# Second norm's factor multiplied into the gate product and into the down projection's sum; squares summed on VectorE

## The chip, the cores and the metric

The program runs on the eight cores of one Trainium2 chip. Every core executes the same instructions; the token positions are dealt out to the cores. A core has a matrix engine (TensorE, PE in the profile), VectorE (DVE), ScalarE (ACT), GpSimd (POOL) and SyncE (SP), which issues most transfers. The metric is device time in microseconds of the slowest core, from the first to the last instruction and what the runtime adds around it. Three runs of the kernel before are known: median 1120.71 us, 1120.42 to 1177.14.

## The reference

One layer of a streaming encoder for 2048 prompt tokens and 32 new ones, of width 1024: a normed input projection, forgetting attention and gated linear attention, an output projection, a gated feed-forward of inner width 2816, and a final norm. The change lies in the last lines:

```python
def _rmsnorm(x, g):
    y = x * rsqrt(mean(square(x)) + EPS)
    return y * g

y_p = y_p + _merge(fox_o, gla_o, gr, gla_norm_g, w_out)          # output projection
h   = _rmsnorm(y_p, norm2_g)                                     # second norm
y_p = y_p + (silu(h @ w_gate) * (h @ w_up)) @ w_down             # feed-forward
y   = _rmsnorm(y_p, final_norm_g)                                # final norm
```

The factor 1/sqrt(mean square + EPS) of a norm is one number for each token. The same is done for the 32 new tokens. All is float32.

## The kernel before

Three stages follow one another: `project` (to about 470 us), `attend` (to about 860) and `merge_and_ffn`, which holds the change. In the last stage a core owns 260 tokens. Activations lie with features on the 128 partitions and tokens along the row, so a block of 128 features is one `128x260` operand. `x2` holds the residual stream in 8 blocks, `h2` the normed activations, `a2` the 22 blocks of the feed-forward's inner activations.

A float32 product is made of three passes over rounded parts: an operand is split into a rounded high part (HI) and the difference to it (LO), and HI*HI, HI*LO and LO*HI are added up in PSUM. Activations are split so once (`m2`, `h2`, `a2`), and weights tile by tile.

The work is a list of 68 tiles (`TILES`): 8 of the output projection (`out`), 22 pairs of a gate and an up tile, and 8 pairs of down tiles. A tile of the first two kinds is 8 blocks deep (24 matmuls), one of down 11 (33 matmuls); a down pair adds up in one PSUM bank. Weights arrive in a ring of 6 raw tiles; ScalarE rounds a tile (`high_w`, line 1728), which must wait until the tile 4 places ahead is done; the difference is made on GpSimd for even tiles and on VectorE for odd ones (line 1686). Gate tiles are even and up tiles odd. Products go to six PSUM banks in turn; the banks 6 and 7 take the sums of squares.

Each engine has its own program, written out in order, with semaphores between them.

- In the projection, VectorE adds a tile to `x2` (line 1800), ScalarE squares the block (line 1739), and TensorE adds the squares over the partitions with a matrix of ones (`total`, line 1867), one block behind the products.
- Then ScalarE takes the root (line 1732), VectorE its reciprocal (line 1784, `inv_n`), VectorE scales the blocks by it and by the norm's weights (line 1780), ScalarE rounds them (line 1753) and VectorE takes the difference (line 1807).
- In the gate and up loop, ScalarE reads the gate's bank for a sigmoid (line 1758), VectorE multiplies the gate by it (line 1812) and the up tile by that (line 1818, `act_in`), ScalarE rounds `act_in` of the cycle before (line 1762) and VectorE takes its difference (line 1789, `a`).
- In the down loop VectorE adds each pair's sum to `x2` (line 1823), ScalarE squares it, and TensorE sums the squares, one pair behind.
- At the end come the root, the reciprocal, eight scalings on VectorE (line 1780) and eight stores from SyncE's queue (line 1709).

Of the kernel before, what the change touches and what calls it, by code (L numbers as in the profile page):

```python
# [16 lines left out]
F32 = mybir.dt.float32  # L17
# [7 lines left out]
P = 128  # L25
# [1603 lines left out]
FBANKS = 6  # L1629
N_GATE, N_DOWN = KD, KD + 2 * NF  # L1630


def merge_and_ffn(nc, d):
    with ExitStack() as ctx:  # L1634
# [12 lines left out]
        rms = sb("rms_n", [P, 2, OWN])  # L1647
        inv = sb("inv_n", [P, 2, OWN])
        sg = sb("sg_n", [P, 2, OWN])
        act_in = sb("act_in", [P, 2, OWN])  # L1650
        a2 = sb("a2", [P, 2, NF, OWN], F32R)
# [7 lines left out]
            sem("m_hi"), sem("m_lo"), sem("added"), sem("squared_n"), sem("totaled_n"), sem("rooted_n"), sem("inverted_n"))  # L1659
        scaled, h_hi, h_lo = sem("scaled_n"), sem("h_hi_n"), sem("h_lo_n")  # L1660
        sig, silu, a_made, a_hi, a_lo = sem("sig_n"), sem("silu"), sem("a_made"), sem("a_hi"), sem("a_lo")
        y_added, y_scaled, y_stored = sem("y_added"), sem("y_scaled"), d["y_stored"]
        block = ctx.enter_context(nc.Block())
# [25 lines left out]
        def _(sp):  # L1689
# [15 lines left out]
            for t in range(RAW, NTILE):  # L1705
                load(t)
            for k in range(KD):
                sp.wait_ge(y_scaled, k + 1)
                sp.dma_start(d["yT"][k * P:(k + 1) * P, :], y[:, k]).then_inc(y_stored, 16)
            sp.wait_ge(y_stored, 16 * KD)  # L1710

        @block.gpsimd
        def _(pool):
            pool.memset(ones[:], 1.0).then_inc(filled, 1)
            pool.memset(eps[:], EPS).then_inc(filled, 1)
            for t in range(0, NTILE, 2):
                subtract_high(pool, t).then_inc(w_lo_even, 1)

        @block.scalar
        def _(act):  # L1720
# [13 lines left out]
            def square(i):  # L1734
                k = i % KD
                act.wait_ge(added if i < KD else y_added, k + 1)
                if i >= KD:
                    act.wait_ge(h_lo, KD)
                act.activation(sq[:, k], (x2 if i < KD else y)[:, k], ACT.Square).then_inc(squared, 1)  # L1739
# [5 lines left out]
            for t in range(1, SPLIT):  # L1745
                high_w(t)
            for t in range(KD):
                high_w(t + SPLIT)
                square(t)
            root(0)  # L1750
            for k in range(KD):
                act.wait_ge(scaled, k + 1)
                act.activation(h2[:, HI, k], sq[:, k], ACT.Copy).then_inc(h_hi, 1)
            for n in range(NF):
                act.wait_ge(tile_done, gate_tile(n) + 1)
                if n >= 2:
                    act.wait_ge(silu, n - 1)
                act.activation(sg[:, n % 2], bank(gate_tile(n)), ACT.Sigmoid).then_inc(sig, 1)
                high_w(gate_tile(n) + SPLIT)
                if n:  # L1760
                    act.wait_ge(a_made, n)
                    act.activation(a2[:, HI, n - 1], act_in[:, (n - 1) % 2], ACT.Copy).then_inc(a_hi, 1)  # L1762
                high_w(gate_tile(n) + 1 + SPLIT)
            act.wait_ge(a_made, NF)
            act.activation(a2[:, HI, NF - 1], act_in[:, (NF - 1) % 2], ACT.Copy).then_inc(a_hi, 1)
            for n in range(KD):
                for i in range(2):
                    if down_tile(n, i) + SPLIT < NTILE:
                        high_w(down_tile(n, i) + SPLIT)
                square(KD + n)  # L1770
            root(1)

        @block.vector
        def _(dve):
# [3 lines left out]

            def scale(k, i, src, g, out):
                return dve.scalar_tensor_tensor(out=out[:, k], in0=src[:, k], scalar=g[:, k:k + 1], in1=inv[:, i], op0=ALU.mult, op1=ALU.mult)  # L1780

# [12 lines left out]
            for t in range(SPLIT):  # L1794
                low_w(t)
            dve.wait_ge(x_in, 16)
            for t in range(KD):
# [3 lines left out]
            dve.wait_ge(c_in, 32)  # L1801
            invert(0)
            for k in range(KD):
                scale(k, 0, x2, g2, sq).then_inc(scaled, 1)
                if k:
                    dve.wait_ge(h_hi, k)
                    dve.tensor_tensor(h2[:, LO, k - 1], sq[:, k - 1], h2[:, HI, k - 1].bitcast(F32), ALU.subtract).then_inc(h_lo, 1)  # L1807
            dve.wait_ge(h_hi, KD)
            dve.tensor_tensor(h2[:, LO, KD - 1], sq[:, KD - 1], h2[:, HI, KD - 1].bitcast(F32), ALU.subtract).then_inc(h_lo, 1)
# [15 lines left out]
            for k in range(KD):  # L1825
                scale(k, 1, y, gf, y).then_inc(y_scaled, 1)

        @block.tensor
        def _(pe):
            pe.wait_ge(filled, 2)  # L1830

            def free_bank(t):
# [30 lines left out]

            def total(i, k):

                pe.wait_ge(squared, i * KD + k + 1)
                last = pe.matmul(ps[:, FBANKS + i, 0:OWN], ones[:], sq[:, k], start=k == 0, stop=k == KD - 1)  # L1867
                if k == KD - 1:
                    last.then_inc(totaled, 1)

            for t in range(KD):
                product(t)
                if t:
                    total(0, t - 1)
            total(0, KD - 1)
            for t in range(N_GATE, NTILE):
                product(t)
                if t >= down_tile(1, 1) and TILES[t][2] == 1:
                    total(1, TILES[t][1] - 1)
            total(1, KD - 1)  # L1880

# [120 lines left out]
```

## Time and profile before

| what | value |
|---|---|
| median of three runs | 1120.71 us |
| profiled execution | 1125.54 us |
| its span on the slowest core (core 7) | 1124.0 us |
| spans of the eight cores | 1106.4 to 1124.0 us |
| TensorE busy | 936.1 us (83%) |
| VectorE, ScalarE, GpSimd busy | 498.2, 355.0, 244.0 us |
| mean granted TensorE clock, core 7 | 0.870 |

The spans count from each core's first instruction. The profiled execution is one run, 4.8 us above the median of the others, so a comparison within the trace stands on its own. The page's share of busy time is an average over three stages that have different limits; for a change in the last stage only that stage's rows count. A matmul of 128x260 appears with 0.28 us, but the next one starts about 0.12 us after it; pitches, not durations, tell TensorE's speed.

### The profile page before, as it was taken

To read this page: it belongs to the slowest core of one execution; us is meant where nothing else is said; L and a number is where in the kernel's file an instruction comes from. 1 tells how busy PE (TensorE), PEld (TensorE's weight loads), DVE (VectorE), ACT (ScalarE), POOL (GpSimd) and SP (SyncE) were. 2 spreads that over 40 slices of the span, in tenths; PEclk is the share of its full clock that TensorE was granted. 3 is DMA by queue.
4 is the path that set the end of the run, shared out by engine and by line. 5 is a ranking of instruction groups with operands and counts; after the bars stand their busy time and mean duration, and the time that the engine had idled before them with its cause. 6 is when DMAs were issued, how large, how long until landed. Compare 5 with 4: busy or idle time off the path is not lost. (4 is left out here: it accounts for less than half of the span.)

```text
span 1124.0 us, 16095 instructions; the slowest of 8 cores (1106.4 to 1124.0 us)
## 1 busy us (share of the span) xinstructions
PE 936.1 (83%) x5528; PEld 774.4 (69%) x5528; DVE 498.2 (44%) x798; ACT 355.0 (32%) x580; POOL 244.0 (22%) x117
## 2 busy tenths in 40 slices
PE   0699998999999999704589788988893879999995
PEld 0697686677678678701257576766673869999995
DVE  2831563542640371025665435344412457777422
ACT  2522221401421431120333434233311544444431
POOL 2440021200110120133222122222000414444440
PEclk9999999999999999955686689676665889999998
DMA  9113314213213524198963545620004626556611
GB/s 291 59 31 95 118 58 150 66 68 140 85 68 104 178 76 142 46 224 194 254 176 111 122 102 143 215 48 20 20 1 133 252 83 195 174 183 225 210 54 39
DMA packets 60975, 139.18 MB, mean 124 GB/s; under 512 B 10304, under 2 KB 29520, under 8 KB 55984
## 3 DMA queue, kind: packets, MB, share of 16 engines
q1 hardware_dynamic: 58432, 127.48, 38.0%
q10 hardware_dynamic: 2464, 10.66, 3.0%
q8 instruction: 47, 0.77, 0.3%
q14 instruction: 32, 0.26, 0.1%
HBM read 108.77 MB, written 29.35 MB: 123 GB/s over the span
## 5 line engine op out<-in xcount | busy, mean ns | idle before, releaser
L1860 PE MATMUL ps_ffn<-h,wsp_n 128*128 128x260 f32 x1056 | 130.3, 286 | 4.7 <-DVE h L1807 4.6
L1860 PEld LDWEIGHTS ps_ffn<-h,wsp_n 128*128 128x128 f32 x1056 | 129.6, 190 | 5.9 <-issue 5.8
L697 PE MATMUL ps_project<-h_high,w_high 128*128 128x512 f32 (+2 forms) x320 | 118.7, 371 | 2.0 <-POOL h_low L385 2.0
L1686 POOL TENSOR_TENSOR wsp_n<-wraw_n,wsp_n 128x1024 fp32r<-128x1024 f32 (+1 forms) x34 | 88.0, 2587 | 144.2 <-ACT wsp_n L1728 144.2
L697 PE MATMUL ps_project<-h_high,w_low 128*128 128x512 f32 (+2 forms) x320 | 117.2, 366 | 0.0
L697 PE MATMUL ps_project<-h_low,w_high 128*128 128x512 f32 (+2 forms) x320 | 116.8, 365 | 0.0
L1035 POOL TENSOR_TENSOR kx<-kx,kr 128x1024 f32<-128x1024 f32 (+1 forms) x27 | 61.5, 2283 | 223.9 <-ACT kx L1088 223.9
L697 PE MATMUL ps_project<-w_high,h_high 128*128 128x512 f32 (+1 forms) x272 | 107.1, 394 | 0.0
L385 POOL TENSOR_TENSOR h_low<-x_raw,h_high 128x2048 fp32r<-128x2048 f32 (+2 forms) x10 | 42.5, 4249 | 295.6 <-ACT h_high L425 295.6
L697 PE MATMUL ps_project<-w_low,h_high 128*128 128x512 f32 (+1 forms) x272 | 106.0, 390 | 0.0
L697 PE MATMUL ps_project<-w_high,h_low 128*128 128x512 f32 (+1 forms) x272 | 106.0, 390 | 0.0
L1728 ACT ACTIVATE wsp_n<-wraw_n 128x1024 fp32r<-128x1024 f32 (+1 forms) x68 | 76.9, 1133 | 52.5 <-PE ps_ffn L1860 52.3
L1435 PE MATMUL ps_attend<-ka,qa 128*128 128x512 f32 x48 | 29.7, 619 | 56.9 <-DVE qb L1170 34.3
L697 PEld LDWEIGHTS ps_project<-h_high,w_high 128*128 128x128 f32 x320 | 68.2, 213 | 10.9 <-issue 2.5
L697 PEld LDWEIGHTS ps_project<-h_low,w_high 128*128 128x128 f32 x320 | 68.4, 214 | 8.0
L697 PEld LDWEIGHTS ps_project<-h_high,w_low 128*128 128x128 f32 x320 | 68.0, 213 | 8.1
L1686 DVE TENSOR_TENSOR wsp_n<-wraw_n,wsp_n 128x1024 fp32r<-128x1024 f32 (+1 forms) x34 | 45.6, 1345 | 53.3 <-ACT wsp_n L1728 53.3
L1467 PE MATMUL ps_attend<-pt,va 128*64 128x256 f32 (+15 forms) x256 | 55.7, 362 | 15.9 <-DVE ot L1196 15.9
L1860 PE MATMUL ps_ffn<-a,wsp_n 128*128 128x260 f32 x528 | 65.7, 285 | 0.0
L1860 PEld LDWEIGHTS ps_ffn<-a,wsp_n 128*128 128x128 f32 x528 | 64.3, 188 | 0.4
L697 PEld LDWEIGHTS ps_project<-w_high,h_high 128*128 128x128 f32 (+1 forms) x272 | 49.8, 183 | 17.7 <-issue 6.1
L1789 DVE TENSOR_TENSOR a<-act_in,a 128x260 fp32r<-128x260 f32 x22 | 52.8, 2398 | 18.0 <-ACT a L1762 17.1
(196 smaller groups left out, 1537.7 us busy)
## 6 DMA issues: line engine op xcount, KB each, us to landing
w_raw<-in_w_in SPq DMA_DIRECT2D x24, 512.0 KB, 12.5
wraw_n<-in_w_gate SPq DMA_DIRECT2D x22, 512.0 KB, 3.5
wraw_n<-in_w_up SPq DMA_DIRECT2D x22, 512.0 KB, 5.0
wraw_n<-in_w_down SPq DMA_DIRECT2D x16, 704.0 KB, 4.7
x_raw<-in_x_all ACTq DMA_DIRECT2D x8, 1024.0 KB, 8.9
cache<-in_cache_k SPq DMA_DIRECT2D x8, 1024.0 KB, 13.5
cache<-in_cache_v SPq DMA_DIRECT2D x8, 1024.0 KB, 6.9
out_new_kT<-stage SPq DMA_DIRECT2D x16, 256.0 KB, 3.3
```

The costliest lines, as they stand in the source:

```text
L385: pool.tensor_tensor(xs_view(i, h_ring[LO]), xs_view(i, x_raw), xs_view(i, h_high).bitcast(F32), ALU.subtract).then_inc(h_lo, 1)
L697: last = pe.matmul(out, lhs, rhs, start=k == 0 and m == 0, stop=k == KD - 1 and m == 2)
L1035: pool.tensor_tensor(x, x, kr[:, b:b + 1, :, 0:n].to_broadcast([P, 2, 2, n]), ALU.mult).then_inc(kx_step, 1)
L1435: pe.matmul(out, qa[:, b, rows], ka[:, b, cols], start=True, stop=False)
L1467: last = pe.matmul(ps[0:HD, B_FO, first:OP], va[:, (h // 2) % 2, key, (h % 2) * HD:(h % 2 + 1) * HD], pt[:, m % 2, base + first:base + OP] ...
L1686: return e.tensor_tensor(wsp[:, t % SPLIT, LO, 0:k], wraw[:, t % RAW, 0:k], wsp[:, t % SPLIT, HI, 0:k].bitcast(F32), ALU.subtract)
L1728: act.activation(wsp[:, t % SPLIT, HI, 0:k], wraw[:, t % RAW, 0:k], ACT.Copy).then_inc(w_hi, 1)
L1789: dve.tensor_tensor(a2[:, LO, n], act_in[:, n % 2], a2[:, HI, n].bitcast(F32), ALU.subtract).then_inc(a_lo, 1)
L1860: last = pe.matmul(bank(t), wsp[:, t % SPLIT, w, k], rhs, start=i == 0 and k == 0 and m == 0, stop=(kind != "down" or i == 1) and k == dep ...
```

## The change

The second norm's factor no longer goes into `h2`. `h2` now holds `x2` times the norm's weights: ScalarE rounds it as soon as a block of `x2` is there, inside the projection's loop, and VectorE takes the difference (`low_h`). The gate product is multiplied by the factor on VectorE (`zz_n`), the sigmoid reads that, VectorE multiplies the two, and the up product (not scaled) by the result. So `act_in` lacks the factor of the up product, and the down sum is multiplied by it once (`yd_n`) ahead of the addition of `x2`.

The squares of blocks 0 to 6 are added up on VectorE (`sum_squares`), and TensorE sums over the partitions twice, once for that sum and once for the last block; the two stand behind the first gate tile, and in the down loop around the last tile. In the final scaling VectorE makes five blocks in one step each; for the other three ScalarE multiplies by the norm's weights within the down loop, GpSimd multiplies by the factor, and ScalarE issues their stores. A root of a dummy value stands on ScalarE between the gate and the down loop.

The core of the diff (declarations are left out):

```diff
@@ gpsimd
             for t in range(0, NTILE, 2):
                 subtract_high(pool, t).then_inc(w_lo_even, 1)
+            pool.wait_ge(inverted, 2)
+            for k in range(ON_DVE, KD):
+                pool.wait_ge(y_weighted, k - ON_DVE + 1)
+                pool.tensor_tensor(y[:, k], y[:, k], inv[:, 1], ALU.mult).then_inc(y_scaled_pool, 1)
@@ scalar
+            act.wait_ge(c_in, 32)
             for t in range(KD):
                 high_w(t + SPLIT)
+                act.wait_ge(added, t + 1)
+                act.activation(h2[:, HI, t], x2[:, t], ACT.Copy, scale=g2[:, t:t + 1]).then_inc(h_hi, 1)
                 square(t)
             root(0)
-            for k in range(KD):
-                act.wait_ge(scaled, k + 1)
-                act.activation(h2[:, HI, k], sq[:, k], ACT.Copy).then_inc(h_hi, 1)
             for n in range(NF):
-                act.wait_ge(tile_done, gate_tile(n) + 1)
+                act.wait_ge(z_made, n + 1)
                 if n >= 2:
                     act.wait_ge(silu, n - 1)
-                act.activation(sg[:, n % 2], bank(gate_tile(n)), ACT.Sigmoid).then_inc(sig, 1)
+                act.activation(sg[:, n % 2], zz[:, n % 2], ACT.Sigmoid).then_inc(sig, 1)
                 high_w(gate_tile(n) + SPLIT)
...
+            act.activation(warm[:], eps[:], ACT.Sqrt)
             for n in range(KD):
...
                 square(KD + n)
+                if n >= ON_DVE:
+                    act.wait_ge(squared, KD + n + 1)
+                    act.activation(y[:, n], y[:, n], ACT.Copy, scale=gf[:, n:n + 1]).then_inc(y_weighted, 1)
             root(1)
+            for k in range(ON_DVE, KD):
+                act.wait_ge(y_scaled_pool, k - ON_DVE + 1)
+                act.dma_start(d["yT"][k * P:(k + 1) * P, :], y[:, k]).then_inc(y_stored, 16)
@@ vector
+            def sum_squares(i, k):
+                dve.wait_ge(squared, KD * i + k + 1)
...
+                dve.tensor_tensor(sq[:, 0], sq[:, 0], sq[:, k], ALU.add).then_inc(sq_sum, 1)
+            def low_h(k):
+                dve.wait_ge(h_hi, k + 1)
+                dve.scalar_tensor_tensor(out=h2[:, LO, k], in0=x2[:, k], scalar=g2[:, k:k + 1], in1=h2[:, HI, k].bitcast(F32),
+                                         op0=ALU.mult, op1=ALU.subtract).then_inc(h_lo, 1)
...
             for n in range(NF):
-                dve.wait_ge(sig, n + 1)
-                dve.tensor_tensor(sg[:, n % 2], bank(gate_tile(n)), sg[:, n % 2], ALU.mult).then_inc(silu, 1)
+                dve.wait_ge(tile_done, gate_tile(n) + 1)
+                if n == 0:
+                    invert(0)
+                dve.tensor_tensor(zz[:, n % 2], bank(gate_tile(n)), inv[:, 0], ALU.mult).then_inc(z_made, 1)
                 if n:
                     low_a(n - 1)
                 low_w(gate_tile(n) + 1 + SPLIT)
+                dve.wait_ge(sig, n + 1)
+                dve.wait_ge(z_made, n + 1)
+                dve.tensor_tensor(zz[:, n % 2], zz[:, n % 2], sg[:, n % 2], ALU.mult).then_inc(silu, 1)
+                dve.wait_ge(silu, n + 1)
                 dve.wait_ge(tile_done, gate_tile(n) + 2)
-                dve.wait_ge(silu, n + 1)
-                dve.tensor_tensor(act_in[:, n % 2], bank(gate_tile(n) + 1), sg[:, n % 2], ALU.mult).then_inc(a_made, 1)
+                dve.tensor_tensor(act_in[:, n % 2], bank(gate_tile(n) + 1), zz[:, n % 2], ALU.mult).then_inc(a_made, 1)
             low_a(NF - 1)
             for n in range(KD):
                 low_w(down_tile(n, 1) + SPLIT)
+                if n > 1:
+                    sum_squares(1, n - 1)
                 dve.wait_ge(tile_done, down_tile(n, 1) + 1)
...
-                dve.tensor_tensor(y[:, n], bank(down_tile(n, 1)), x2[:, n], ALU.add).then_inc(y_added, 1)
+                dve.tensor_tensor(yd[:], bank(down_tile(n, 1)), inv[:, 0], ALU.mult).then_inc(y_down, 1)
+                dve.wait_ge(y_down, n + 1)
+                dve.tensor_tensor(y[:, n], yd[:], x2[:, n], ALU.add).then_inc(y_added, 1)
             invert(1)
-            for k in range(KD):
-                scale(k, 1, y, gf, y).then_inc(y_scaled, 1)
+            for k in range(ON_DVE):
+                dve.scalar_tensor_tensor(out=y[:, k], in0=y[:, k], scalar=gf[:, k:k + 1], in1=inv[:, 1],
+                                         op0=ALU.mult, op1=ALU.mult).then_inc(y_scaled, 1)
@@ tensor
-                    pe.wait_ge(a_made if up else silu, f + 1)
+                    pe.wait_ge(a_made if up else z_made, f + 1)
```

The order on VectorE in one cycle of the gate and up loop (`wsp_n` is the weight difference, `a` the difference of the inner activation of the cycle before, `zz_n` the scaled gate) was:

```order
L1812 TENSOR_TENSOR sg_n<-ps_ffn,sg_n 128x260
L1789 TENSOR_TENSOR a<-act_in,a 128x260
L1686 TENSOR_TENSOR wsp_n<-wraw_n,wsp_n 128x1024
L1818 TENSOR_TENSOR act_in<-ps_ffn,sg_n 128x260
L1812 TENSOR_TENSOR sg_n<-ps_ffn,sg_n 128x260
```

and is now:

```order
L1837 TENSOR_TENSOR zz_n<-ps_ffn,inv_n 128x260
L1815 TENSOR_TENSOR a<-act_in,a 128x260
L1692 TENSOR_TENSOR wsp_n<-wraw_n,wsp_n 128x1024
L1843 TENSOR_TENSOR zz_n<-zz_n,sg_n 128x260
L1846 TENSOR_TENSOR act_in<-ps_ffn,zz_n 128x260
L1837 TENSOR_TENSOR zz_n<-ps_ffn,inv_n 128x260
```

The product with the sigmoid stood first in the cycle; now the scaled gate stands there, and the product with the sigmoid has moved behind the weight difference.

TensorE's order from the last projection tile to the down tiles (`m`, `h` and `a` are the activations of the projection, of gate and up, and of down; `sq_n` with `ones_n` is a sum over the partitions) was:

```order
L1867 MATMUL ps_ffn<-sq_n,ones_n 128x260
L1860 MATMUL ps_ffn<-m,wsp_n 128x260 x24
L1867 MATMUL ps_ffn<-sq_n,ones_n 128x260 x2
L1860 MATMUL ps_ffn<-h,wsp_n 128x260 x1056
L1860 MATMUL ps_ffn<-a,wsp_n 128x260 x132
L1867 MATMUL ps_ffn<-sq_n,ones_n 128x260
L1860 MATMUL ps_ffn<-a,wsp_n 128x260 x66
```

and the whole stage is now:

```order
L1895 MATMUL ps_ffn<-m,wsp_n 128x260 x192
L1895 MATMUL ps_ffn<-h,wsp_n 128x260 x24
L1906 MATMUL ps_ffn<-sq_n,ones_n 128x260
L1903 MATMUL ps_ffn<-sq_n,ones_n 128x260
L1895 MATMUL ps_ffn<-h,wsp_n 128x260 x1032
L1895 MATMUL ps_ffn<-a,wsp_n 128x260 x495
L1906 MATMUL ps_ffn<-sq_n,ones_n 128x260
L1895 MATMUL ps_ffn<-a,wsp_n 128x260 x33
L1903 MATMUL ps_ffn<-sq_n,ones_n 128x260
```

Sixteen sums between tiles became four, two of them behind the first gate tile.

VectorE's order around the last projection tile (`x` is the addition to `x2`, `h` the difference of `h2`) was:

```order
L1686 TENSOR_TENSOR wsp_n<-wraw_n,wsp_n 128x1024
L1800 TENSOR_TENSOR x<-ps_ffn,x 128x260
L1784 RECIPROCAL inv_n<-rms_n 128x260
L1780 SCALAR_TENSOR_TENSOR sq_n<-x,g,inv_n 128x260 x2
L1807 TENSOR_TENSOR h<-sq_n,h 128x260
```

and is now:

```order
L1692 TENSOR_TENSOR wsp_n<-wraw_n,wsp_n 128x1024
L1827 TENSOR_TENSOR x<-ps_ffn,x 128x260
L1805 SCALAR_TENSOR_TENSOR h<-x,g,h 128x260
L1801 TENSOR_TENSOR sq_n<-sq_n 128x260
L1805 SCALAR_TENSOR_TENSOR h<-x,g,h 128x260
L1810 RECIPROCAL inv_n<-rms_n 128x260
L1837 TENSOR_TENSOR zz_n<-ps_ffn,inv_n 128x260
```

The differences of `h2` now stand ahead of the reciprocal, and the eight scalings ahead of them are gone.

## Rows read from the trace of the kernel before

**Rows 1.** Busy by stage, core 7: stretch, length, busy time (instructions) by engine, granted clock, DMA.
```profile
880.00:909.00 29.00, 25.29 (x186) 23.39 (x184) 9.28 (x14) 11.50 (x16) 9.57 (x4) 0.97 0.56 190
909.00:919.00 10.00, 5.33 (x22) 4.56 (x21) 7.96 (x17) 3.83 (x9) 0.00 (x0) 0.56 0.09 34
919.00:1044.00 125.00, 124.95 (x1034) 124.98 (x1035) 91.12 (x85) 60.50 (x87) 51.61 (x22) 1.00 0.57 184
1044.00:1110.00 66.00, 66.00 (x542) 65.64 (x541) 17.61 (x17) 21.11 (x21) 21.88 (x7) 1.00 0.32 101
```

**Rows 2.** Chain of waits in the output projection: start us, length us, what.
```profile
890.65 1.07 ACT wsp_n L1728
...
894.03 0.68 PE ps_ffn L1867 x2
894.71 2.89 PE ps_ffn L1860 x24
...
897.68 1.07 ACT wsp_n L1728
```

**Rows 3.** Chain of waits from the last projection tile to the gate tiles.
```profile
904.74 1.07 ACT wsp_n L1728
...
909.42 0.49 ACT rms_n L1732
...
910.00 1.79 DVE inv_n L1784
...
913.91 4.41 PE ps_ffn L1860 x18
...
919.05 141.11 PE ps_ffn L1860 x1167
```

**Rows 4.** Timeline, one gate and up cycle: start, length, instruction, idle before it.
```profile
931.37 0.39 ACT L1758 ACTIVATE sg_n<-ps_ffn 128x260 f32<-128x260 f32 x1 [1.89 <-PE ps_ffn L1860]
931.65 1.05 ACT L1728 ACTIVATE wsp_n<-wraw_n 128x1024 fp32r<-128x1024 f32 x1
931.86 0.43 DVE L1812 TENSOR_TENSOR sg_n<-ps_ffn,sg_n 128x260 f32<-128x260 f32 x1 [0.69 <-ACT sg_n L1758]
...
932.85 2.39 POOL L1686 TENSOR_TENSOR wsp_n<-wraw_n,wsp_n 128x1024 fp32r<-128x1024 f32 x1 [3.44 <-ACT wsp_n L1728]
933.11 2.41 DVE L1789 TENSOR_TENSOR a<-act_in,a 128x260 fp32r<-128x260 f32 x1 [0.82 <-ACT a L1762]
...
935.45 1.21 DVE L1686 TENSOR_TENSOR wsp_n<-wraw_n,wsp_n 128x1024 fp32r<-128x1024 f32 x1
936.59 0.41 DVE L1818 TENSOR_TENSOR act_in<-ps_ffn,sg_n 128x260 f32<-128x260 f32 x1
```

**Rows 5.** Line 1789 (the difference a): duration ns minimum/median/maximum, start range.
```profile
L1789 DVE TENSOR_TENSOR a<-act_in,a x22: 430/2412/3241, 927.3 to 1049.6; 128x260 fp32r<-128x260 f32 x22
```

**Rows 6.** Timeline at the turn from gate and up to down.
```profile
1043.37 3.22 POOL L1686 TENSOR_TENSOR wsp_n<-wraw_n,wsp_n 128x1408 fp32r<-128x1408 f32 x1 [2.59 <-ACT wsp_n L1728]
...
1052.34 1.39 ACT L1728 ACTIVATE wsp_n<-wraw_n 128x1408 fp32r<-128x1408 f32 x1 [1.52 <-PE ps_ffn L1860]
```

**Rows 7.** Timeline of the tail after the last matmul.
```profile
1112.36 1.28 ACT L1732 ACT_TABLE_LOAD   x1 [0.90 <-PE ps_ffn L1867]
...
1116.12 3.29 DVE L1780 SCALAR_TENSOR_TENSOR mraw<-mraw,gf,inv_n 128x260 f32<-128x260 f32 x8
1116.68 3.90 SPq L1709 DMA_DIRECT2D out_yT<-mraw  x8
```

**Rows 8.** Chain of waits in the down projection: one sum, one pair.
```profile
1060.16 0.44 PE ps_ffn L1867 x2
1060.60 7.93 PE ps_ffn L1860 x66
```

**Rows 9.** Groups by shape, GpSimd: mean ns of one after busy us.
```profile
L1035 POOL TENSOR_TENSOR kx<-kx,kr 128x128 f32<-128x128 f32 x3 | 1.7, 587 | 17.4 <-ACT kx L1088 17.4
L385 POOL TENSOR_TENSOR h_low<-x_raw,h_high 128x256 fp32r<-128x256 f32 x1 | 1.1, 1071 | 1.8 <-ACT h_high L425 1.8
```

More of the change, by code:

```diff
@@ L1630 @@
 N_GATE, N_DOWN = KD, KD + 2 * NF
+ON_DVE = 5
 def merge_and_ffn(nc, d):
@@ L1648, in merge_and_ffn @@
         inv = sb("inv_n", [P, 2, OWN])
+        zz = sb("zz_n", [P, 2, OWN])
         sg = sb("sg_n", [P, 2, OWN])
+        yd = sb("yd_n", [P, OWN])
+        warm = sb("warm_n", [P, 1])
         act_in = sb("act_in", [P, 2, OWN])
@@ L1659, in merge_and_ffn @@
             sem("m_hi"), sem("m_lo"), sem("added"), sem("squared_n"), sem("totaled_n"), sem("rooted_n"), sem("inverted_n"))
-        scaled, h_hi, h_lo = sem("scaled_n"), sem("h_hi_n"), sem("h_lo_n")
-        sig, silu, a_made, a_hi, a_lo = sem("sig_n"), sem("silu"), sem("a_made"), sem("a_hi"), sem("a_lo")
-        y_added, y_scaled, y_stored = sem("y_added"), sem("y_scaled"), d["y_stored"]
+        h_hi, h_lo, sq_sum = sem("h_hi_n"), sem("h_lo_n"), sem("sq_sum")
+        z_made, sig, silu, a_made, a_hi, a_lo, y_down = (
+            sem("z_made"), sem("sig_n"), sem("silu"), sem("a_made"), sem("a_hi"), sem("a_lo"), sem("y_down"))
+        y_added, y_weighted, y_scaled, y_scaled_pool, y_stored = (
+            sem("y_added"), sem("y_weighted"), sem("y_scaled"), sem("y_scaled_pool"), d["y_stored"])
         block = ctx.enter_context(nc.Block())
@@ L1737, in square @@
                 if i >= KD:
-                    act.wait_ge(h_lo, KD)
+                    act.wait_ge(totaled, 1)
                 act.activation(sq[:, k], (x2 if i < KD else y)[:, k], ACT.Square).then_inc(squared, 1)
@@ L1796, in _ @@
             dve.wait_ge(x_in, 16)
+            dve.wait_ge(c_in, 32)
             for t in range(KD):
@@ L1800, in _ @@
                 dve.tensor_tensor(x2[:, t], bank(t), x2[:, t], ALU.add).then_inc(added, 1)
[L1801 to L1809, printed above, removed]
+                if t:
+                    low_h(t - 1)
+                if t > 1:
+                    sum_squares(0, t - 1)
+            low_h(KD - 1)
             for n in range(NF):
-                dve.wait_ge(sig, n + 1)
-                dve.tensor_tensor(sg[:, n % 2], bank(gate_tile(n)), sg[:, n % 2], ALU.mult).then_inc(silu, 1)
+                dve.wait_ge(tile_done, gate_tile(n) + 1)
+                if n == 0:
+                    invert(0)
+                dve.tensor_tensor(zz[:, n % 2], bank(gate_tile(n)), inv[:, 0], ALU.mult).then_inc(z_made, 1)
                 if n:
@@ L1821, in _ @@
                 low_w(down_tile(n, 1) + SPLIT)
+                if n > 1:
+                    sum_squares(1, n - 1)
                 dve.wait_ge(tile_done, down_tile(n, 1) + 1)
-                dve.tensor_tensor(y[:, n], bank(down_tile(n, 1)), x2[:, n], ALU.add).then_inc(y_added, 1)
+                if n:
+                    dve.wait_ge(y_added, n)
+                dve.tensor_tensor(yd[:], bank(down_tile(n, 1)), inv[:, 0], ALU.mult).then_inc(y_down, 1)
+                dve.wait_ge(y_down, n + 1)
+                dve.tensor_tensor(y[:, n], yd[:], x2[:, n], ALU.add).then_inc(y_added, 1)
             invert(1)
-            for k in range(KD):
-                scale(k, 1, y, gf, y).then_inc(y_scaled, 1)
+            for k in range(ON_DVE):
+                dve.scalar_tensor_tensor(out=y[:, k], in0=y[:, k], scalar=gf[:, k:k + 1], in1=inv[:, 1],
+                                         op0=ALU.mult, op1=ALU.mult).then_inc(y_scaled, 1)
         @block.tensor
@@ L1862, in product, with total @@
                 last.then_inc(tile_done, 1)
[L1864 to L1871, printed above, removed]
+            def total(i, last):
+                if last:
+                    pe.wait_ge(squared, KD * (i + 1))
+                    pe.matmul(ps[:, FBANKS + i, 0:OWN], ones[:], sq[:, KD - 1], start=False, stop=True).then_inc(totaled, 1)
+                else:
+                    pe.wait_ge(sq_sum, (KD - 2) * (i + 1))
+                    pe.matmul(ps[:, FBANKS + i, 0:OWN], ones[:], sq[:, 0], start=True, stop=False)
+            for t in range(N_GATE + 1):
                 product(t)
[L1873 to L1876, printed above, removed]
+            total(0, False)
+            total(0, True)
+            for t in range(N_GATE + 1, NTILE - 1):
                 product(t)
-                if t >= down_tile(1, 1) and TILES[t][2] == 1:
-                    total(1, TILES[t][1] - 1)
-            total(1, KD - 1)
+            total(1, False)
+            product(NTILE - 1)
+            total(1, True)
 SCRATCH = {
```

4 lines of the change are left out of this document (2 added, 2 removed).

## The prediction, made before the changed kernel ran

> **What bounds the kernel now.** I read four views. The table by stage comes first, to see which engine is full where. The chain of waits says what ends last in each piece. The timeline gives the pitch of each engine there, and the groups by line give durations. The change lies wholly in the last stage, from 862 us on. The stages ahead keep their instructions, so only this part can move.
>
> The stage falls into four pieces. In the output projection the matmuls are not the bound: the chain goes round once per two tiles, weight rounding, addition, square, sum over partitions, product, and the pitch is 897.68 - 890.65 = 7.03 us, of which one tile's 24 matmuls are 2.89 [rows 2]. Then comes a hole. The rounding that follows the last projection tile starts at 904.74, the first gate tile's first matmul at 913.91, the second tile (the first up tile) at 919.05; between lie the last sums, the root, a 1.79 us reciprocal and the scaling [rows 3]. Matmuls just after it run at 4.41/18 = 0.245 us each, against 141.11/1167 = 0.121 later, and the granted clock of 909 to 919 is 0.56, mostly 1.2 of its two levels 1.2 and 2.4 GHz [rows 1, 3]. From 919 to 1110 TensorE is never idle [rows 1]: a pair of gate and up tile is 48 x 0.121 = 5.80 us, and nothing else there sets the pace. The tail after the last matmul is a serial chain [rows 7].
>
> **The change, part by part.** *Projection.* The eight sums over partitions leave the loop, and with them the wait for the square. ScalarE adds eight scaled roundings and VectorE eight differences and six additions of squares. Per pair of tiles VectorE then has 1.2 + 6 x 0.45 = 3.9 us, ScalarE 2 x 1.07 + 4 x 0.42 = 3.8; TensorE's 5.80 covers both, so they cost nothing (uncovered: up to 1.3 a pair). The pitch becomes 5.80: three pairs, -3.7. The loop now also waits for the norm weights, queued right behind the input rows that its first addition needs anyway: 0 to +1, I take 0.
>
> *Hole.* Before, from the end of the last projection tile (904.65) to the second tile's start is 14.4 us [rows 3]. Now the rounding of h needs no factor. After the last projection tile: weight rounding 0.09 + 1.07; VectorE's weight difference 0.10 and 1.14 to the next step; there the addition, the h difference and the addition of squares 0.35 + 0.40 + 0.34 from start to start, and the last h difference 0.48; hand-over 0.14, the last eighth of the first gate tile 0.36, two sums 0.88. That adds to 5.35, so -9.0. The second tile starts 12.7 earlier, at about 906.3.
>
> *Gate and up loop.* This is where it is given back. Before, VectorE's four steps of a cycle hang on ScalarE's sigmoid, which reads PSUM and waits for TensorE alone; ScalarE can run ahead of VectorE. Now the sigmoid reads z, VectorE makes z only after the previous product, and that product waits for the previous sigmoid: a closed ring with no slot to run ahead. Round it with the pitches of [rows 4]: z 0.43 + 0.10 (as the other PSUM products of that shape); sigmoid to weight rounding 931.65 - 931.37 = 0.28; rounding to GpSimd's difference 1.20; GpSimd to VectorE's weight difference 935.45 - 932.85 = 2.60; that to the next step 1.14; sigmoid product 0.43 + 0.10 (it now precedes its successor directly); up product to next z 0.34. Sum **6.62 us against 5.80**. The 2.60 is the heart: VectorE's small difference `a` starts 0.26 after GpSimd's and takes 2.41, where the shortest one takes 0.43 [rows 4, 5]. It is held until GpSimd ends, in nearly all 22 cycles (the median is 2412 ns) [rows 5]. Nothing in the new order moves it: on ScalarE rounding still precedes the rounding of `a`, so GpSimd still starts first. TensorE follows, since the next gate tile's weights come from that same GpSimd step.
> The ring starts with the first factor: 906.3 + 0.25, root 0.59, reciprocal 1.89, hand-over 0.10: z at 909.1. The first cycle carries the 1.28 us table load and a held difference: 7.5, so 916.6. Nineteen cycles: +125.8. Two with down weights have a GpSimd step of 3.22 instead of 2.39 [rows 4, 6], and rounding and VectorE's difference are longer by the same 1408/1024: 8.2 each. Then the last `a`, rounded and subtracted, 1.0, and the last eleventh of the second down tile 0.5: about 1060.3. Before, that tile ended at 1052.3, just ahead of the step that waited for it [rows 6]. **+8.0**, the 12.7 included; TensorE's lead is used up after some fifteen cycles.
>
> *Clock at the turn to down.* TensorE waits there for the last two `a`, about 1.3 and 3.0 us. Before, the like idle ahead of the gates was followed by the low clock [rows 1, 3]. Half of ten microseconds is 5, none is 0: I take +2.
>
> *Down.* Seven sums of 0.44 stand between its tiles, one is left [rows 8]: -2.6. The squares' additions, one product by the factor and the wait between it and the addition lie beside 7.93 us of matmuls per pair [rows 8]; the left sum waits for a chain of 2.1 us behind the tile before last, covered by a 3.97 us tile. The early root table (1.28 us on ScalarE) precedes weights needed some 3 us later: nothing.
>
> *Tail.* +0.53 for the added product, -1.29 for the table load that is no longer there [rows 7]. The eight scalings took 3.29 and their stores 3.90 from one queue [rows 7], the last issue some 0.6 behind. Now five lie on VectorE at 0.40 apart and three on GpSimd. No row has GpSimd's product at 260 columns: 0.59 at 128 and 1.07 at 256, a single one [rows 9], are the ends; the two sizes of the weight step, 2.39 and 3.22 for 384 columns more [rows 4, 6], give 0.74, and I take that. By [rows 4] a VectorE step with two SBUF operands doesn't run beside GpSimd's, so they alternate: 5 x 0.40 + 3 x 0.74 + 0.1 = 4.3, +1.0, and two queues give the 0.6 back. Tail -0.4; side by side it would be -2.3, with GpSimd's upper end +0.6.
> The Trainium skill (SBUF — State Buffer, "Who interferes with whom") says that a VectorE instruction with two SBUF inputs and a GpSimd instruction that reads SBUF exclude each other for the whole instruction, whoever starts first. By that rule the split scaling alternates, tail -0.4; without it -2.3. The held `a` of 2.41 us agrees with it.
>
> **Sum:** +8.0 + 2 - 2.6 - 0.4 = +7. The profiled execution has 1125.5 us (span 1124.0); +7 gives 1132.5. The median of the runs, 1120.7, is 4.8 below the profiled one, and against it the forecast is **1128**. Its own range: clock -2 to +3, tail -1.9 to +1, 0.1 us a cycle either way for 21 cycles, 1 for the first pieces: 1121 to 1135.
>
> **The rivals.** *TensorE stays the bound* (the other side: faster). If `a` isn't held, the ring is 6.62 - 2.60 + 1.22 = 5.24 (VectorE's weight step then waits for ScalarE's second rounding alone), under 5.80. Then -12.7 - 2.6 - 0.4 = -15.7: 1105. It decides at a ring of 5.80, that is a hold shorter by 0.8. For it: z and the product of the sigmoid stand elsewhere in the cycle, so the phase of GpSimd may shift. Against it: the order on ScalarE that makes GpSimd first is unchanged. Chance 0.12.
>
> *The clock falls in the gate loop* (slower still). The ring leaves TensorE idle 0.8 us in each 6.6. Against it: from 880 to 909 TensorE was busy 25.29 of 29 us, 0.87 as in the ring (5.80 of 6.62), and the granted clock was 0.97 [rows 1]. For it: idle in one piece per cycle, and the hole's fall. Matmuls at 0.245 us use up the 0.8 of slack first: if half the time were low, a pair would take 48 x 0.183 = 8.8, or +2.2 x 21 = +46: 1174; if a seventh were low, the slack eats it. Something between, +10 to +46. Chance 0.13, half of it beyond +22.
> The Trainium skill (TensorE: Matmul & The Clock Gate, "A second HAM failure mode: psum-queue depth-cycling") says that short idles between groups of matmuls can make the clock swing. By it the time would lie in that rival's span; the loop before has no idle, so no row shows it for this loop.
>
> *The table load isn't saved* (the change doesn't do what it says): a later function could call for another table. The early load is followed by copies and squares alone, which ran under either table before. +1.3, inside the main range, chance 0.05, in the forecast's.
>
> **How the numbers follow.** Forecast 0.75 (1121 to 1135), faster rival 0.12, clock rival 0.13. The range 1112 to 1140 takes the forecast whole, the start of the clock rival and cases in which the hold shrinks partly. Two per cent of 1121 is 22 us, about what a measurement of this kernel tells from no change: the largest gain I can find is 16, so faster by over 2% gets 0.02; slower 0.06; within 0.92.
>
> **What would show it.** In the changed profile: (1) the projection's pitch 5.8 a pair; (2) the first up tile about 12.7 earlier; (3) VectorE's z, the product with the sigmoid and the up product in a period of 6.6, `a` still at 2.4, TensorE idle about 0.8 a pair, waiting for GpSimd's weights; (4) idles of 1 and 3 us ahead of the second down tile's end; (5) no sums between down tiles; (6) no table load behind the last sum, and scalings on VectorE stretched to about 0.9 beside GpSimd's. The forecast is wrong if the period in (3) is 5.8, or if the granted clock between 919 and 1044 falls below 1.00.

## The result, and the profile after

The changed kernel takes **1137.49 us** (median of five runs, 1130.87 to 1202.36) against 1120.71 (1119.15 to 1177.14) for the kernel before on the same chip. The ratio is **1.012, 95% interval 1.008 to 1.016**: 13 us slower, 9 to 18 by the interval. In the run of 1202.36 us the granted clock of one die was about 0.80 instead of 0.89; the ratio leaves such runs out. The profiled execution took 1137.49 us; its slowest core is core 1, with a span of 1135.8.

Since cores enter the last stage at different times, all lengths of the stage below count from its first weight rounding to the end of the core's span. Before, the mean over eight cores is 252.6 us (253.3 on core 7, whose rows stand ahead of the prediction); after, it is 263.3 (261.0 on core 1): **+10.7**. A second profile of each kernel, told of below, gives 253.0 and 262.5. That this stage alone accounts for most of the loss agrees with the interval.

Of the page, the busy time and share of the span by engine:

```profile
PE 937.0 (82%) x5504; PEld 774.1 (68%) x5504; DVE 519.9 (46%) x829; ACT 353.4 (31%) x584; POOL 249.3 (22%) x120
```

VectorE is busy for 519.9 us instead of 498.2, the others for nearly the same time as before; the stage tells more. Busy by stretch, core 1: length, then busy time (instructions) of TensorE, its weight loads, VectorE, ScalarE and GpSimd, then granted clock, DMA share, GB/s. The four stretches are the projection, the gate and up loop, its last two cycles with the turn, and the down loop.

```profile
879.00:908.00 29.00, 27.93 (x210) 27.73 (x210) 16.75 (x33) 15.95 (x26) 14.75 (x5) 0.91 0.66 223
...
923.00:1048.00 125.00, 111.41 (x889) 108.14 (x889) 86.97 (x92) 48.34 (x73) 44.99 (x19) 1.00 0.49 161
1048.00:1067.00 19.00, 14.46 (x106) 14.11 (x105) 13.06 (x14) 7.79 (x10) 6.41 (x2) 0.91 0.58 192
1067.00:1123.00 56.00, 56.00 (x466) 55.94 (x466) 28.59 (x26) 19.88 (x23) 19.38 (x6) 1.00 0.27 90
```

Where [rows 1] had 124.95 of 125 us of TensorE, there are now 111.41: 13.6 us of idle time at full clock. The waits of TensorE from 920 to 1070 name what it waits for (total, times, longest):

```profile
PE ps_ffn L1895 <- POOL wsp_n L1692: 13.6, 19, 0.8
PE ps_ffn L1895 <- DVE a L1815: 4.5, 2, 2.6
```

The difference `a` in all 22 cycles (minimum/median/maximum in ns, range of starts) is as before [rows 5]:

```profile
L1815 DVE TENSOR_TENSOR a<-act_in,a x22: 429/2398/3247, 923.0 to 1066.3; 128x260 fp32r<-128x260 f32 x22
```

One cycle of the gate and up loop in the timeline (start, length, instruction, idle before it), to be held against [rows 4]:

```profile
968.00 0.43 DVE L1837 TENSOR_TENSOR zz_n<-ps_ffn,inv_n 128x260 f32<-128x260 f32 x1
968.57 0.42 ACT L1768 ACTIVATE sg_n<-zz_n 128x260 f32<-128x260 f32 x1 [4.23 <-DVE zz_n L1837]
968.90 1.04 ACT L1738 ACTIVATE wsp_n<-wraw_n 128x1024 fp32r<-128x1024 f32 x1
970.09 2.39 POOL L1692 TENSOR_TENSOR wsp_n<-wraw_n,wsp_n 128x1024 fp32r<-128x1024 f32 x1 [4.48 <-ACT wsp_n L1738]
970.35 2.40 DVE L1815 TENSOR_TENSOR a<-act_in,a 128x260 fp32r<-128x260 f32 x1 [1.93 <-ACT a L1772]
972.68 1.21 DVE L1692 TENSOR_TENSOR wsp_n<-wraw_n,wsp_n 128x1024 fp32r<-128x1024 f32 x1
972.73 5.53 PE L1895 MATMUL ps_ffn<-h,wsp_n 128*128 128x260 f32 x44 [0.83 <-POOL wsp_n L1692]
973.82 0.42 DVE L1843 TENSOR_TENSOR zz_n<-zz_n,sg_n 128x260 f32<-128x260 f32 x1
974.40 0.43 DVE L1846 TENSOR_TENSOR act_in<-ps_ffn,zz_n 128x260 f32<-128x260 f32 x1 [0.17 <-DVE zz_n L1843]
974.75 0.42 DVE L1837 TENSOR_TENSOR zz_n<-ps_ffn,inv_n 128x260 f32<-128x260 f32 x1
```

The ring can be read off from start to start: scaled gate to sigmoid 0.57, to ScalarE's weight rounding 0.33, to GpSimd's difference 1.19, to VectorE's weight difference 2.59, to the product with the sigmoid 1.14, to the up product 0.58, to the next scaled gate 0.35: **6.75 us**, and that is the period. TensorE needs 5.80 for a pair and sits idle until the GpSimd difference has ended: 0.83 in this cycle, and 0.70 to 0.83 in 18 of the 19 waits above. (The record of a matmul is longer than its pitch, so the idle time shown is a little less than 6.75 - 5.80 = 0.95.) ScalarE sat idle for 4.23 us until the scaled gate came, where in [rows 4] it waited for TensorE.

The chain of waits at the start and at the end of the stage (start, length, what):

```profile
878.87 25.91 PE ps_ffn L1895 x192
...
909.05 0.60 PE ps_ffn L1895 x3
909.64 0.44 PE ps_ffn L1906 x2
910.08 0.45 PE ps_ffn L1903 x2
...
913.08 0.44 DVE zz_n L1837
...
1066.26 0.44 DVE a L1815
...
1066.84 52.15 PE ps_ffn L1895 x432
1118.99 0.44 PE ps_ffn L1906 x2
1119.43 3.97 PE ps_ffn L1895 x33
```

The projection is now one unbroken run of matmuls. Of the hole [rows 3] the chain keeps 4.3 us of ScalarE's and VectorE's steps, from 904.78 to 909.05; TensorE makes most of the first gate tile in them and sits idle for 1.5. The down loop holds one sum instead of one per pair [rows 8].

### The profile page after: what moved, and what is told of

Same layout as the page of the kernel before. It is cut to its first block and busy times, and to the rows that moved or that the text cites. A ratio compares the mean times of both kernels' runs of the same rounds, so it can differ in the third digit from the quotient of the medians.

```text
span 1135.8 us, 16162 instructions; the slowest of 8 cores (1117.3 to 1135.8 us)
## 1 busy us (share of the span) xinstructions
PE 937.0 (82%) x5504; PEld 774.1 (68%) x5504; DVE 519.9 (46%) x829; ACT 353.4 (31%) x584; POOL 249.3 (22%) x120
## 5 line engine op out<-in xcount | busy, mean ns | idle before, releaser
L1895 PE MATMUL ps_ffn<-h,wsp_n 128*128 128x260 f32 x1056 | 132.7, 285 | 15.1 <-POOL wsp_n L1692 13.6
L1692 POOL TENSOR_TENSOR wsp_n<-wraw_n,wsp_n 128x1024 fp32r<-128x1024 f32 (+1 forms) x34 | 90.5, 2662 | 153.7 <-ACT wsp_n L1738 153.6
L1738 ACT ACTIVATE wsp_n<-wraw_n 128x1024 fp32r<-128x1024 f32 (+1 forms) x68 | 75.4, 1121 | 5.8 <-PE ps_ffn L1895 5.8
L1692 DVE TENSOR_TENSOR wsp_n<-wraw_n,wsp_n 128x1024 fp32r<-128x1024 f32 (+1 forms) x34 | 57.2, 1684 | 34.6 <-ACT wsp_n L1738 34.6
## 6 DMA issues: line engine op xcount, KB each, us to landing
w_raw<-in_w_in SPq DMA_DIRECT2D x24, 512.0 KB, 12.4
```

Of the source, the lines that this page charges most:

```text
L1692: return e.tensor_tensor(wsp[:, t % SPLIT, LO, 0:k], wraw[:, t % RAW, 0:k], wsp[:, t % SPLIT, HI, 0:k].bitcast(F32), ALU.subtract)
L1738: act.activation(wsp[:, t % SPLIT, HI, 0:k], wraw[:, t % RAW, 0:k], ACT.Copy).then_inc(w_hi, 1)
L1895: last = pe.matmul(bank(t), wsp[:, t % SPLIT, w, k], rhs, start=i == 0 and k == 0 and m == 0, stop=(kind != "down" or i == 1) and k == dep ...
```

## The experiments

**The changed kernel and the kernel before, once more.** Both without an edit.

> The changed kernel once more, beside the others on one chip. Both theories: the last stage takes about 10 us longer than before (from the first weight rounding to the end 262 to 264 us against 252.6), the gate and up cycle 6.74 us. If the part of the measured +13.8 beyond +10 belongs to the change, the ratio comes out near 1.012 again; if it is the scatter of when the slowest core enters the last stage, the ratio comes out anywhere from 1.006 to 1.014.

Measured: 1139.31 us, ratio 1.013 (1.010 to 1.017), stage 262.5 in the mean of the cores, period 6.75. So the loss is there a second time. In four profiles of the two kernels the slowest core enters the stage between 866 and 875 us, though both run the same instructions until then. This scatter goes into the time of the slowest core, and is why small differences below are read from the stage and not from one run. The mean span of the eight cores is steadier: over the runs that the ratio of this batch compares it is 1114.6 us before (14 runs) and 1124.3 after (4 runs). That is +9.7, what the stage alone has grown by.

> The kernel before once more, with a profile. The last stage (first weight rounding to the end) takes 252 to 253.5 us on every core, as in the first profile; if so, the changed kernel's +10 in that stage is no accident of one profile. The slowest core's entry into the last stage, which the change cannot reach, lies anywhere from 866 to 875 us, as in the nine profiles at hand; if it lies clearly below 866, the kernel before enters earlier, and the part of the time difference beyond the stage's +10 would lie there.

Measured: 1121.13 us, stage 252.4 to 253.4 on all cores, mean 253.0; slowest entry 866.5.

**The products first.** The product with the sigmoid and the up product move ahead of the difference `a` and the weight difference. All instructions and their number stay.

```diff
                 dve.tensor_tensor(zz[:, n % 2], bank(gate_tile(n)), inv[:, 0], ALU.mult).then_inc(z_made, 1)
-                if n:
-                    low_a(n - 1)
-                low_w(gate_tile(n) + 1 + SPLIT)
                 dve.wait_ge(sig, n + 1)
...
                 dve.tensor_tensor(act_in[:, n % 2], bank(gate_tile(n) + 1), zz[:, n % 2], ALU.mult).then_inc(a_made, 1)
+                if n:
+                    low_a(n - 1)
+                low_w(gate_tile(n) + 1 + SPLIT)
```

> The same instructions as the changed kernel; on VectorE the product with the sigmoid and the up product stand right behind z, ahead of the difference a and the weight difference. Theory A (closed ring with GpSimd's hold in it): the two products fall into time in which VectorE waits anyway, the ring is 0.57 + 0.33 + 1.18 + 2.60 + 1.14 = 5.82, the period 5.80 to 5.86, a still takes 2.4 us, and the time is 5 to 8 us under the kernel before (about 1114). Theory B (VectorE simply has too much work, one instruction more per cycle and one operand moved to SBUF): the work is the same, the period stays at 6.7 and the time at the changed kernel's (+9 to +14 us).

Measured: **1117.85 us, ratio 0.994 (0.991 to 0.997)**, stage 247.4, mean span of the cores 1108.2, period 5.825. One cycle in its timeline:

```profile
971.34 0.42 DVE L1837 TENSOR_TENSOR zz_n<-ps_ffn,inv_n 128x260 f32<-128x260 f32 x1
971.90 0.42 ACT L1768 ACTIVATE sg_n<-zz_n 128x260 f32<-128x260 f32 x1 [3.19 <-DVE zz_n L1837]
972.23 1.05 ACT L1738 ACTIVATE wsp_n<-wraw_n 128x1024 fp32r<-128x1024 f32 x1
972.50 0.43 DVE L1840 TENSOR_TENSOR zz_n<-zz_n,sg_n 128x260 f32<-128x260 f32 x1 [0.74 <-ACT sg_n L1768]
973.42 2.40 POOL L1692 TENSOR_TENSOR wsp_n<-wraw_n,wsp_n 128x1024 fp32r<-128x1024 f32 x1 [3.42 <-ACT wsp_n L1738]
973.69 2.42 DVE L1815 TENSOR_TENSOR a<-act_in,a 128x260 fp32r<-128x260 f32 x1 [0.16 <-ACT a L1772]
976.02 1.21 DVE L1692 TENSOR_TENSOR wsp_n<-wraw_n,wsp_n 128x1024 fp32r<-128x1024 f32 x1
977.16 0.42 DVE L1837 TENSOR_TENSOR zz_n<-ps_ffn,inv_n 128x260 f32<-128x260 f32 x1
```

`a` is held as long as before (2.42), and VectorE does the same work, so the amount of VectorE's work isn't the cause. What is gone from the ring is the 0.58 and the 0.35 of the two products: 0.56 + 0.33 + 1.19 + 2.60 + 1.14 = 5.82. The ring is still closed and now as long as TensorE's need. So it can't catch up, and a delay at the start stays: the second sigmoid comes 5.4 us after the first (2.2 to 3.1 in the next version), behind the table load and a weight difference of VectorE that is held for 2.57 us. At the turn TensorE still waits 4.2 us for the last `a`.

**The next scaled gate early.** On top of that, the scaled gate of the next cycle moves ahead of the weight difference; the first one, with the reciprocal, stands ahead of the loop. The diff is against the version above, and leaves the head of the loop out.

```diff
...
+                if n + 1 < NF:
+                    dve.wait_ge(tile_done, gate_tile(n + 1) + 1)
+                    dve.tensor_tensor(zz[:, (n + 1) % 2], bank(gate_tile(n + 1)), inv[:, 0], ALU.mult).then_inc(z_made, 1)
                 low_w(gate_tile(n) + 1 + SPLIT)
```

> As e1_products_first, and z of the next pair is made ahead of the weight difference, so that GpSimd's step and the held a are in the ring, but VectorE's weight difference is not. Theory A: ring 0.57 + 0.33 + 1.18 + 2.39 + 0.28 = 4.75, under TensorE's 5.80, so TensorE is the bound again: period 5.80, no idle of TensorE in the loop, no wait at the turn to down, and the gains of the other parts stay: -12.7 - 2.6 - 0.5 = about -16 us against the kernel before (1105). Theory B: period 6.7, as the changed kernel.

Measured: **1109.41 us, ratio 0.988 (0.985 to 0.991)**: this version beats both kernels. Its stage is 237.7 us, 15.1 less than the mean of the two profiles before (252.8), and the mean span of the cores falls by as much, from 1114.6 to 1099.5 (6 runs). Busy by stretch as above, TensorE alone, and part of its timeline:

```profile
923.00:1040.00 117.00, 117.00 (x971) 1.00 0.61 197
```

```profile
972.58 2.40 POOL L1692 TENSOR_TENSOR wsp_n<-wraw_n,wsp_n 128x1024 fp32r<-128x1024 f32 x1 [3.28 <-ACT wsp_n L1738]
...
973.74 1.53 DVE L1815 TENSOR_TENSOR a<-act_in,a 128x260 fp32r<-128x260 f32 x1
976.29 0.43 DVE L1847 TENSOR_TENSOR zz_n<-ps_ffn,inv_n 128x260 f32<-128x260 f32 x1 [1.03 <-PE ps_ffn L1897]
```

TensorE is never idle there, and VectorE waits for TensorE instead. `a` now starts later in the GpSimd step and is held for 1.5 us rather than 2.4; it still ends with that step, but nothing in this loop waits for it. Of the 15.7 us that the rival "TensorE stays the bound" gave for this, the stage shows 15.1, once the order lets it.

**Two cuts of the GpSimd step**, in the changed kernel's own order, for the gate tiles from the third to the last (the diffs leave the `else` branch out): GpSimd makes the difference of half of a tile's columns only, or writes zeros and reads nothing.

```diff
+                if N_GATE + SPLIT <= t < N_DOWN:
+                    pool.wait_ge(w_hi, t + 1)
+                    pool.tensor_tensor(wsp[:, t % SPLIT, LO, 0:KD // 2], wraw[:, t % RAW, 0:KD // 2], wsp[:, t % SPLIT, HI, 0:KD // 2].bitcast(F32), ALU.subtract).then_inc(w_lo_even, 1)
...
```

```diff
+                if N_GATE + SPLIT <= t < N_DOWN:
+                    pool.wait_ge(w_hi, t + 1)
+                    pool.memset(wsp[:, t % SPLIT, LO, 0:KD].bitcast(F32), 0.0).then_inc(w_lo_even, 1)
...
```

> The changed kernel's order, but from the third gate tile to the last GpSimd makes only half of the columns of its weight difference (the other half of that low part is left as it was, so that part of the product is left out). GpSimd's step then takes about 1.28 us instead of 2.39. Theory A (GpSimd's step is in the ring and the held a passes it on): a falls from 2.4 to about 1.3 us, the ring from 6.74 to 5.63, so the period is TensorE's 5.80 and the last stage 13 us or more under the kernel before's 252.6. Theory B (VectorE's own work sets the period): VectorE's instructions are the same, the period stays at 6.7.

> The changed kernel's order, but in the gate loop GpSimd writes zeros into the low part instead of taking the difference (the low part of these weights is left out): a GpSimd step that reads nothing in SBUF, about 1.0 us by the earlier memsets (0.64 at 640 columns), at the same place and overlapping a. If it is reading on both sides that excludes, a is back at 0.43 us although GpSimd runs beside it; if any GpSimd step holds VectorE's, a takes about 1.0 us. Either way the ring is under 5.80 and the period is TensorE's; theory B says 6.7.

Measured, one run each beside 1127.54 for the kernel before: 1111.43 and 1110.82 us, stages 238.5 to 243.3 and 238.4 to 241.3. The GpSimd step, `a`, and all 22 of `a` (minimum/median/maximum in ns), first with half the columns, then with zeros:

```profile
968.09 1.29 POOL L1725 TENSOR_TENSOR wsp_n<-wraw_n,wsp_n 128x512 fp32r<-128x512 f32 x1 [4.47 <-ACT wsp_n L1742]
968.36 1.31 DVE L1819 TENSOR_TENSOR a<-act_in,a 128x260 fp32r<-128x260 f32 x1 [2.04 <-ACT a L1776]
L1819 DVE TENSOR_TENSOR a<-act_in,a x22: 429/1314/3247, 917.2 to 1039.9; 128x260 fp32r<-128x260 f32 x22
```

```profile
966.20 0.96 POOL L1725 MEMSET wsp_n<- 128x1024 f32 x1 [4.95 <-ACT wsp_n L1742]
966.49 0.43 DVE L1819 TENSOR_TENSOR a<-act_in,a 128x260 fp32r<-128x260 f32 x1 [2.04 <-ACT a L1776]
L1819 DVE TENSOR_TENSOR a<-act_in,a x22: 428/430/3250, 916.8 to 1039.4; 128x260 fp32r<-128x260 f32 x22
```

`a` shrinks with the GpSimd step, 2.40 to 1.31, and is not held at all beside one that only writes, though that one runs for 0.96 us across the whole of `a`. So it isn't GpSimd's being busy that holds `a`, which reads two operands from SBUF; it is held beside a GpSimd step that reads from SBUF too, and not beside one that only writes. That agrees with the Trainium skill (SBUF — State Buffer, "Who interferes with whom"), which names reading by GpSimd as the condition. In both the ring falls under 5.80 (with half the columns the median from scaled gate to scaled gate is 5.66) and TensorE is the bound again: busy without a gap from 940 to 1030, here with half the columns (TensorE alone, columns as above).

```profile
940.00:1030.00 90.00, 90.00 (x747) 1.00 0.61 192
```

The stages, 240.6 and 239.6 in the mean, are 12 and 13 us under the kernel before; with half the columns 13 or more was expected. The steps for the down tiles were left whole, `a` is held beside them for 3.25 us, and TensorE waits at the turn for 2.4 and 2.1 us.

**All eight final scalings on VectorE** (`ON_DVE = 8`, in the changed kernel). ScalarE's three products by the norm's weights go too, and all stores are issued from SyncE's queue.

> All eight final scalings on VectorE, none on GpSimd, all stores from SyncE's queue; the rest as the changed kernel. Theory A (VectorE's step with two SBUF operands and GpSimd's exclude each other): each scaling is back at 0.48 us, 0.40 apart, the eight take 3.3 us against the 3.5 of the split, and the stores of one queue lag by up to 0.7: the end lies -0.2 to +0.7 us from the changed kernel's. Rival: the split runs side by side and is worth 1.5 us or more, then the end comes 1.5 us or more later.

Measured: 1136.35 us, ratio 1.013 (1.009 to 1.016), beside 1.013 for the changed kernel in the same batch: no difference in the time. The tails, first of the changed kernel (core 1), then of this one (core 2):

```profile
1126.59 1.78 DVE L1810 RECIPROCAL inv_n<-rms_n 128x260 f32<-128x260 f32 x1 [2.06 <-ACT rms_n L1742]
1128.47 3.51 DVE L1860 SCALAR_TENSOR_TENSOR mraw<-mraw,gf,inv_n 128x260 f32<-128x260 f32 x5
1128.57 2.73 POOL L1727 TENSOR_TENSOR mraw<-mraw,inv_n 128x260 f32<-128x260 f32 x3 [17.40 <-DVE inv_n L1810]
```

```profile
1106.43 1.78 DVE L1810 RECIPROCAL inv_n<-rms_n 128x260 f32<-128x260 f32 x1 [2.06 <-ACT rms_n L1742]
1108.31 3.29 DVE L1860 SCALAR_TENSOR_TENSOR mraw<-mraw,gf,inv_n 128x260 f32<-128x260 f32 x8
```

Five scalings beside three on GpSimd take 3.51 us, eight on VectorE alone 3.29: the split makes the arithmetic 0.2 longer. VectorE's five steps start 0.41, 0.88, 0.88 and 0.88 apart, so each of the three GpSimd products adds 0.47 to a step: the two engines alternate. With the stores from two queues the split gives that back: from the reciprocal's start to the end of the span it is 9.4 in the mean over 14 cores of the changed kernel's two profiles against 9.5 over six cores here, each without two cores whose last stores ended some 3 us later. (On these two cores of this run, 0 and 1, the granted clock was also 0.81 through the down loop, and their stages of 272 and 273 us are no measure of the edit; the other six have 261.5 to 264.0.) A difference of 0.1 is below what the timed runs tell.

**No early root**, in the version with the early scaled gate.

```diff
-            act.activation(warm[:], eps[:], ACT.Sqrt)
```

> e5_next_z_early without the root of a dummy value ahead of the down loop. If that root is what brings the table early, a table load of 1.28 us stands between the last sum and the root again and the tail is 1.3 us longer (from the last addition to the reciprocal 3.8 instead of 2.5 us), with nothing else moved. Rival: the load is hidden anyway or occurs elsewhere, the tail stays.

Measured: 1115.13 us in a single run, where the scatter of the slowest core hides 1.3 us; the timeline tells it:

```profile
1101.98 1.28 ACT L1742 ACT_TABLE_LOAD   x1 [0.30 <-PE ps_ffn L1904]
1103.28 0.48 ACT L1742 ACTIVATE rms_n<-ps_ffn,eps_n 128x260 f32<-128x260 f32 x1
```

The load is back behind the last sum, and from the last addition to the last reciprocal it is 3.77 us instead of 2.50, as it was before the change. So the early root saves 1.28 us, and nothing that follows it in the down loop brings the load back.

## Why the prediction was right or wrong

The side was right: slower by about one per cent. 1137.5 is 9 us above the forecast of 1128 and outside its own range, 1121 to 1135; it lies in the wide range, 1112 to 1140, in the part that was left to the clock rival, and that rival did not come. So the mechanism was right and its size too small. By its steps:

- *Projection and hole: right.* The matmuls of the projection follow one another without a wait. The second tile starts 910.53 - 874.88 = 35.65 us after the stage's first weight rounding (874.88 on core 1), before 919.05 - 870.73 = 48.32: 12.7 earlier, as worked out. The first scaled gate stands at 913.08, +38.2; the prediction's was +38.4.
- *Gate and up loop: the mechanism right, its size too small.* `a` is held for 2.40, the ring sets the pace, TensorE waits for GpSimd's weights 0.7 to 0.8 a cycle. But the ring was put at 6.62 and is 6.75. The missing part lies in hand-overs: the sigmoid starts 0.57 after the scaled gate (0.53 assumed), the rounding 0.33 after the sigmoid (0.28), the up product 0.58 after the product with the sigmoid (0.53). The last has a wait for VectorE's own result, of 0.17 idle, where the sum had 0.10. Over the nineteen cycles of the sum these 0.13 are 2.5 us. The second down tile's last three matmuls start at 1066.84, so it ends near 1067.2, +192.3. Before, it ended at 1060.16 - 7.93 = 1052.23, one pair ahead of the sums in [rows 8], or +181.5: **+10.8 where +8.0 stood**.
- *Clock at the turn: nothing on some cores, near the forecast on others.* Each core shows one short stretch of low clock about its waits there, and where it falls decides. TensorE alone, the 18 us ahead of the second down tile's end and the 18 after it, on core 1 and on core 0 (columns as above):

```profile
1048.90:1066.90 18.00, 13.46 (x98) 0.91 0.58 194
1066.90:1084.90 18.00, 18.00 (x150) 1.00 0.54 177
```

```profile
1035.60:1053.60 18.00, 12.34 (x99) 1.00 0.60 192
1053.60:1071.60 18.00, 17.83 (x136) 0.91 0.54 182
```

  On core 1 it falls ahead of the second wait, which takes it up, and costs next to nothing: the 432 matmuls from 1066.84 take 0.121 each. On core 0 it lies in the down loop, and 0.09 of 18 us, 1.6 by estimate, is lost. The forecast took 2.
- *Down: right but for one sum.* One sum of 0.44 is left between the tiles, with no wait beside it. But six stood there before, not seven: between 1052.23 and 1110.37, where the last pair ends, (58.14 - 7 x 7.93) / 0.44 = 6; the seventh ran beside the last addition, off the chain. So the term was 5 x 0.44 = 2.2 and not 2.6; core 1 shows 1.9.
- *Tail: better than forecast.* The chain of waits of before has its last sum ahead of the last pair, which ends at 1102.43 + 7.94 = 1110.37:

```profile
1101.99 0.44 PE ps_ffn L1867 x2
1102.43 7.94 PE ps_ffn L1860 x66
```

  From there to the end it was 1124.0 - 1110.37 = 13.6 and is 1135.8 - 1123.40 = 12.4 on core 1: -1.2 instead of -0.4. The mis-sized term is GpSimd's scaling: the two sorts alternate, as said, but three of them cost 3.51 - 5 x 0.41 = 1.5 us, 0.5 each, where 0.74 was taken from the weight step. On cores 6 and 7 of that profile the last stores ended some 3 us later; in the second profile on none, and with all stores on one queue on two cores again, so this doesn't come from the split.

By these, core 1's stage grew by 10.8 - 1.9 - 1.2 = 7.7 (the middle term is the down loop, from the second down tile's end to the last matmul's: 1110.37 - 1052.23 = 58.1 before, 1123.40 - 1067.2 = 56.2 after), near the forecast's 7, but this is luck: 2.8 too little in the gate loop and 0.7 too much gained in the down loop met 2 of clock that this core did not lose and 0.8 that the tail gained beyond its -0.4: 7 + 2.8 + 0.7 - 2 - 0.8 = 7.7. In the mean over the cores it is +10.7 and +9.5 by the two pairs of profiles. Core 1 lies lower for three reasons: on five of the eight cores the low clock fell into the down loop, the late stores of cores 6 and 7 add 0.7 to the mean of the first pair, and core 7, against which the sum was made, had before a stage 0.6 longer than the mean.

The step from the stage to the metric is the one left: the forecast subtracted the 4.8 us by which the profiled execution stood above the median. By the two ratios the time rose by 13 and 15 us, with intervals that reach down to 9 and 11. So the stage's 10 us explain the loss within the measurement. What the metric has beyond them is how far the slowest core lies above the mean of the eight: 8.4 us before (14 runs), 7.6 and 12.4 in the changed kernel's two batches (4 runs each). The mean itself rises by 9.7, so nothing in the record gives these few microseconds to the change; what makes the slowest core lie further out in one batch stays open.

*The rivals.* "TensorE stays the bound" failed on the point named, the unchanged order on ScalarE that makes GpSimd start first; the version with the early scaled gate then got its gain by another way. "The clock falls in the gate loop" did not come: the granted clock is 1.00 from 923 to 1048, with 0.70 to 0.83 us of idle in 18 of its cycles. For this loop the short idles of which the Trainium skill (TensorE: Matmul & The Clock Gate, "A second HAM failure mode: psum-queue depth-cycling") warns had no effect on the clock. "The table load isn't saved" is refuted by the run without the early root.

## What to carry to other kernels

When an edit makes a step of one engine depend on another engine's step of the same cycle, add up the whole ring from start to start, with every wait in it, and compare it with the pace of the engine that is to be the bound; busy shares (VectorE had 46%) don't show it. If the ring is too long, look for the steps in it that need not be there: here two moves of lines, with no instruction saved, turned +1.2% into -1.2%. Put what the next engine waits for ahead of any step that another engine may hold, and produce it a cycle early if a buffer allows.

## What was not expected of the hardware

A wait of VectorE for its own result cost 0.17 us of idle where instructions that follow without such a wait start about 0.08 before the recorded end of the one ahead (974.75 against 974.40 + 0.43 in the cycle shown). And three GpSimd products of 128x260, recorded with 0.91 to 0.98 us each beside VectorE, cost only 0.5 each in the time of both engines: where two engines alternate like this, the recorded durations contain the wait for the other, and must not be added.
